# Unread products on TensorE at the head of three stages of a two-layer decoder step

**Trace summary.** How to read it: one execution, slowest core, us unless ns; L and a number is a source line. 1 busy time by engine, 2 the same in 40 slices (tenths; PEclk the granted TensorE clock), 3 DMA queues, 4 the chain that set the end, 5 groups by cost and what they waited for, 6 DMA issues and landing times. The chain is left out here.

```text
span 2521.4 us, 49291 instructions
## 1 busy us (share of the span) xinstructions
PE 2309.8 (92%) x18768; PEld 2081.5 (83%) x18768; DVE 1272.8 (50%) x2337; ACT 732.4 (29%) x1061; POOL 343.4 (14%) x574
## 2 busy tenths in 40 slices
PE   8999899999999679999599999976999999988697
PEld 7999899999989647677599999975888888776597
DVE  4337589985547434344346347720333433437543
ACT  5222122223223122222233223211333333224333
POOL 1001100000000122221035010003000000112022
PEclk9999899999999879999799999997999999969799
DMA  8988989988779699999888999976655445613595
GB/s 278 311 300 285 378 302 318 318 300 300 242 271 334 214 376 365 393 397 352 305 311 292 329 330 368 320 260 167 212 194 180 167 167 166 211 40 102 182 345 202
DMA packets 248066, 686.17 MB, mean 272 GB/s; under 512 B 34010, under 2 KB 67330, under 8 KB 244848
## 3 DMA queue, kind: packets, MB, share of 16 engines
q1 hardware_dynamic: 195408, 396.67, 45.6%
q0 software_dynamic: 25920, 251.03, 27.9%
q10 hardware_dynamic: 26624, 36.91, 4.1%
HBM read 631.32 MB, written 250.80 MB: 350 GB/s over the span
## 5 line engine op out<-in xcount | busy, mean ns | idle before, releaser
L391 ACT CAST w_hi<-w 128x2048 fp32r<-128x2048 f32 x176 | 335.6, 1909 | 796.3 <-PE zb L329 233.8
L329 PE MATMUL zb<-xh,w_hi 128*128 128x320 f32 x1664 | 499.2, 313 | 15.9 <-ACT w_hi L391 13.4
L329 PE MATMUL zb<-xl,w_hi 128*128 128x320 f32 x1664 | 495.9, 311 | 0.0
L447 DVE TENSOR_TENSOR w_lo<-w,w_hi 128x2048 fp32r<-128x2048 f32 x180 | 418.3, 2327 | 143.7 <-ACT w_hi L391 131.4
L329 PEld LDWEIGHTS zb<-xh,w_hi 128*128 128x128 f32 x1664 | 317.8, 191 | 19.8 <-issue 10.3
L329 PEld LDWEIGHTS zb<-xl,w_hi 128*128 128x128 f32 x1664 | 316.8, 190 | 0.2
L335 PE MATMUL zb<-xh,w_lo 128*128 128x320 f32 x1664 | 260.9, 308 | 0.0
L2403 PE MATMUL spc<-xtc,cmp_w 128*128 128x254 f32 x1024 | 252.2, 383 | 0.7 <-ACT xtc L2331 0.7
L335 PEld LDWEIGHTS zb<-xh,w_lo 128*128 128x128 f32 x1664 | 248.3, 187 | 0.2 <-DVE w_lo L447 0.2
L329 PE MATMUL zc<-xh,w_hi 128*128 128x320 f32 x704 | 207.9, 310 | 2.0 <-DVE xT L456 1.4
L329 PE MATMUL zc<-xl,w_hi 128*128 128x320 f32 x704 | 207.2, 309 | 0.0
(11 more groups left out here) (432 smaller groups left out, 3496.7 us busy)
## 6 DMA issues: line engine op xcount, KB each, us to landing
out<-in_cache_a_kv POOLq DMA_DIRECT2D x144, 960.0 KB, 6.7
w<-in_w_in_even SPq DMA_DIRECT2D x104, 1024.0 KB, 8.0
ka<-in_cache_a_kv SPq DMA_DIRECT2D x24, 2048.0 KB, 19.2
va<-in_cache_a_kv SPq DMA_DIRECT2D x24, 2048.0 KB, 23.2
w<-in_w_in_odd SPq DMA_DIRECT2D x44, 1024.0 KB, 8.2
sel<-in_cache_c_kv SPq DMA_DIRECT2D x128, 256.0 KB, 5.4
out<-in_cache_a_kv POOLq DMA_DIRECT2D x32, 1008.0 KB, 6.7
raw<-in_cache_c_kv SPq DMA_DIRECT2D x120, 256.0 KB, 4.1
```

The costliest lines, as they stand in the source:

```text
L329: ins = pe.matmul(self.banks[c][:, 0:T], self.hi[:, q % 2, j, c * P:(c + 1) * P], x[:, q * self.kq + j, :], start=(q == 0 and j == 0 and m ...
L391: act.copy(self.hi[:, q % 2, :, :], self.wt[:, q % 4, :, :]).then_inc(self.hi_ready, 1)
L447: dve.tensor_tensor(self.lo[:, q, :, :], self.wt[:, q, :, :], self.hi[:, q % 2, :, :], ALU.subtract).then_inc(self.lo_ready, 1)
```

**Starting point.**

- median of three runs: 2530.29 us (2525.19 to 2531.0)
- profiled execution: 2523.0 us, span 2521.4 us, mean granted TensorE clock 0.951
- TensorE, products: 2309.8 us busy, 92% of the span
- VectorE / ScalarE / GpSimd: 1272.8 / 732.4 / 343.4 us busy
- first instruction of the even output stage: 1224.32 us
- TensorE idle ahead of the even output projection: 19.65 us
- TensorE idle ahead of the odd output projection: 18.25 us
- TensorE idle ahead of the pairs of raw rows: 4.91, 6.01, 4.68, 2.44 us

**Task.**

```python
# even layer (dilated attention beside a convolution module)
mix = jnp.concatenate([o_a * jax.nn.silu(ga), o_b * jax.nn.silu(gb)], axis=-1)
return x + mix @ w_out, new_hists, new_conv          # w_out: 2048 x 2048
...
# odd layer: rows of the paged cache are compressed in overlapping blocks of 32
k_cmp = compress(cs_full[:, :, 0], cmp_pos[0], cmp_w1[0], cmp_b1[0], cmp_w2[0])
v_cmp = compress(cs_full[:, :, 1], cmp_pos[1], cmp_w1[1], cmp_b1[1], cmp_w2[1])
...
return x + (o * jax.nn.silu(gp)) @ w_out, rows, ...
```

**Modification.** A new function issues products of the matrix of ones with the identity into a PSUM bank that is written anew before it is read. It is called with 36 products ahead of `out.pe` in both output projections, and with 16 ahead of each of the eight turns of the first sequence's raw rows.

```diff
+def filler(pe, k, bank, n):
+
+    for _ in range(n):
+        pe.matmul(bank[:, 0:P], k.ones[:, :], k.ident[:, :], start=True, stop=True)
...
 (block_even_out_odd_in)
             def _(pe):
+                filler(pe, k, banks[0], 36)
                 out.pe(pe, lambda e, q: e.wait_ge(mixed.ready, q + 1))
...
 (block_final)
+                filler(pe, k, banks[0], 36)
                 out.pe(pe, lambda e, q: e.wait_ge(mixed.ready, q + 1), each=each)
...
 (block_attend_c)
                 for j in range(NRK):
+                    filler(pe, k, mb, 16)
                     turn_raw(0, j)
```

**Predicted.** TensorE was taken to bound the kernel from each of these stages' first product on: 2530 + 11.5 (both output projections) + 2.5 (raw turns) = 2544 us, 8 times in 10 between 2534 and 2553.

**After the run.** The kernel needs nearly the same time, 0.36% more.

The changed kernel is slower by 0.36%: the ratio of its time to the kernel before is 1.0036, 95% interval 1.0020 to 1.0052. The median of 14 runs is 2534.66 us (2527.8 to 2544.73) beside 2526.69 us for 14 runs of the kernel before (2517.06 to 2536.28), so it lost about 9 us, 5 to 13 by the interval. The profiled execution's span is 2533.1 us.

A forecast was written before the change was run, and what follows sets the result against it.

The forecast's parts named there:

- The length of the 36 fillers: Even output projection: 36 fillers last about 11 us, some 5 at half clock and 6 at full.
- The delay of the first real product: Even output projection: the first real product moves from 1238.33 to about 1244; the odd one loses the same, together +11 to +12 us.
- when the weight loads leave: Even output projection: first weights, issued at 1225.75 before, leave near 1235 behind the fillers and land near 1239 or 1240.
- That the clock falls again and nothing is won back: Output projections: TensorE idles 9 us between last filler and first real product, the clock falls again, nothing is won back.
- The raw turns: 16 fillers with a turn take 4.2 us; turns end near 1742, not 1736.84; half clock cost 2.3 us; net some +2.5 us.
- The sum: Whole kernel: 2530 + 11.5 for both output projections + 2.5 at the raw turns = 2544 us.
- The base: Time of the kernel before from which the sum started: 2530 us.
- slower by over 0.3%: Whole kernel: outcome given a chance of 0.79, beside 0.15 for within 0.3% and 0.06 for faster by over 0.3%.
- The way to the other side that was named: Counters not waiting for fillers: both projections start on time at full clock, save about 2.5 us each; kernel ends at 2526 us.

**Why the prediction was right, and where its sizes were off.**

The main cause of the slowdown is the order of the products and the counters. SyncE may issue the first weight load of an output projection only when TensorE has brought the counters that release it to their first value, and the 36 unread products (the fillers) stood ahead of that: at the even projection the first weight load left 9.2 us after the stage's first instruction instead of 1.4, and the first real product started at 19.0 us instead of 14.0, at the odd one at 18.7 instead of 13.6. With the same products and the counters ahead of them it started at 15.2 and 13.9 us, so 3.8 of the 5.0 us and 4.8 of the 5.1 are the order's; the rest, which goes with products running beside the loads, isn't explained. That kernel took 1.0012 times the time before (0.9990 to 1.0033) where the change takes 1.0036 (1.0020 to 1.0052); these two intervals overlap. With 72 products in the order of the change, and none at the raw turns, the first real products came at 26.8 and 26.5 us, and the ratio was 1.0144 (1.0103 to 1.0184), clear of both.

- The length of the 36 fillers: predicted 11 us, measured 11.20 and 11.06. The granted clock was 0.50 when they began and rose to 1.00 under them, 6.1 and 5.9 us in (predicted some 5). Each filler stands in the trace as two records (36 as x72), a product of the split parts as one (the 32 of a quarter's high part as x32 in the chain). From the start of one filler to the next it took 0.43 us at 0.50 and 0.22 at 1.00, and a record of 254 columns in the kernel before took 0.42 and 0.215 us.
- The delay of the first real product: predicted 5.7 us, measured 5.0 and 5.1. The step that was off is when the weight loads leave. It was taken as the end of the fillers; the loads were issued about 2 us before that end, at the odd projection when 56 of the fillers' 72 records had begun. The first load was about as quick as predicted (4 to 5 us), 5.0 us into idle queues against 7.5 to 7.8 before.
- That the clock falls again and nothing is won back: right. TensorE stood idle for 7.8 and 7.6 us behind the fillers (predicted 9), and the granted clock was at 0.50 under the first real product. It came back after 4.2 and 4.3 us of work, where it took 4.8 and 6.2 before; with no fillers at the projections it took 5.2 and 3.0 in another kernel, so that difference isn't the fillers'.
- The raw turns: predicted +2.5 us net (the prediction's own terms, turns that end 5.2 us later and 2.3 us of half clock saved, give 2.9). In the changed kernel the turns end 4.6 us later, and 2.35 us of that are left at the first transpose of the window cache, so the mechanism was as predicted: 16 products with their turn take 4.0 us, longer than the later rows need (no turn behind the third waits for them), and the products behind them run at a granted clock of 1.00, where it was at 0.50 until 1741.4 us before. The size is less sure than one pair says: up to that transpose the three kernels with products at the raw turns took 76.9 to 77.6 us, the four without 72.6 to 74.5, 4 us apart on average.
- The sum: predicted +14 us, measured about +9 (5 to 13). The three terms read in the profile of the changed kernel do add up to 14.1 (5.8 + 5.9 for the two output stages, 2.35 at the raw turns). That execution was 11.7 us longer than the one of the kernel before, and the rest of the difference lies where both run the same code: 4.5 us more ahead of the even output stage, and some 7 us less behind the head of the odd attention. Most of those 7 are its last sequence, 157.7 us here and 164.5 in the kernel before; the same stretch took 164.5 and 164.0 us in two kernels without products at the raw turns and 150.8 in a third, at granted clocks of 0.87 to 0.97. That the change has a part in it isn't shown, nor where the 5 us between the sum and the measured loss went: the fillers at the projections alone gave a ratio of 1.0043 and the raw turns alone 1.0018, which add up to more than the 1.0036 of both together, but within their intervals.
- The base: the sum started from 2530 us, about the median of three runs; over 14 runs the kernel before has 2526.69. Of the 9.3 us between the predicted 2544 and the measured 2534.66 us, 3.3 are that, and the other 6 are the sum's. The measured time lies only 0.7 us above the lower end of the range (2534). That it came out as slower by over 0.3%, which got a chance of 0.79, is in part luck too: the interval, 0.20 to 0.52%, shows that the kernel is slower, not that it is so by over 0.3%.
- The way to the other side that was named (if the counters go out without waiting for the fillers, both projections start on time at full clock and the kernel ends at 2526 us, 0.998 of the time before) was built, with the counters ahead of the fillers: it isn't faster, 1.0012 (0.9990 to 1.0033). The first real products were on time at the odd projection and 1.2 us late at the even one, and with 36 fillers the clock fell all the same. With 46 fillers and none at the raw turns the ratio was again 1.0012 (0.9994 to 1.0029). The clock then stayed at 1.00 through the first real products of the odd projection in the profiled execution, and yet the second group of weights started 53.7 us after the stage's first instruction, where it started at 52.2 and 52.7 in two kernels without fillers there. What that alternative had wrong is the price, 2.5 us a projection, that half clock was to give back at the end: behind the first group it is the weights' arrival that counts.

Not settled: how much of the raw turns' 2 to 5 us reaches the end, since with that part alone the ratio is 1.0018 with an interval from 0.9999 to 1.0038; and whether products at the raw turns shift where the clock falls hundreds of microseconds later.

**What to carry to other kernels.**

Before work is put into an engine's idle time, look at what that engine releases behind it: here counters in the call right behind the new products held the loads that the idle time was waiting for. With the products ahead of the counters the first weight load left 9.2 us after the even stage's first instruction, with the counters ahead of them 1.4. So fill a wait for data behind the last signal on which the data depends, with work that ends before the data comes; there the products ended 4.1 us (even) and 2.7 us (odd) before the first real one, and it was still 1.2 and 0.3 us late. And count a higher clock as a gain only where the engine sets the pace afterwards, which it did not here: with the clock held at 1.00 the second group of the odd projection started at 53.7 us, without fillers at 52.2 and 52.7. Read which wait ends the next idle time before counting the microseconds won.

**What the runs showed of the hardware.**

- The counters, which TensorE raises by instructions of their own, went out behind most of the products that stand before them in the program, but ahead of the end of the last ones: at the even projection the load that they release was issued 2.1 us before the last of 36 products ended (1237.97, products to 1240.05), and as much with 72 (1248.12 against 1250.19).
- Idle time alone didn't tell whether the clock fell. It fell behind 1.84 and 2.68 us of idle time, with TensorE already back at work, and stayed at 1.00 behind 0.83 us, but also behind 1.90 us ahead of the second group of the even output projection in the kernel before.
- Nor did the code tell when the clock rose. In the odd output projection of two kernels that have the same code there, behind idle times of 18.25 and 18.36 us, it rose after 6.2 us of real work in one and 3.0 in the other.
- In the odd attention's last sequence the same products took less time where the granted clock was higher, 150.77 us at 0.97 against 164.45 us at 0.87. One window from the last raw load to the prompt's first product (us; PE, PEld, DVE, ACT, POOL busy; PEclk; DMA share; GB/s), of the kernel before:

```profile
2078.40:2242.85 164.45, 159.28 (x1169) 131.94 (x1168) 62.53 (x154) 38.60 (x85) 9.93 (x21) 0.87 0.44 145
```

The same window of the kernel with the counters first and 46 products:

```profile
2089.98:2240.75 150.77, 144.61 (x1169) 118.55 (x1169) 62.09 (x154) 38.60 (x85) 9.95 (x21) 0.97 0.48 158
```

The number of products is the same, the time differs by 13.7 us. That is more than the whole change costs, and why its stages had to be read one by one.
